# GpSimd's subtractions in parts of 256 columns, and attention scores with their sign turned

### Which function is being tuned?

```python
# even layer: latent attention, and sliding window with a sink per head
s = where(mask, q @ k.T * 96 ** -0.5, -inf);  p = softmax(s)          # 8 heads
s = q @ k.T * 64 ** -0.5 - slopes * dist                              # 8 heads
m = maximum(max(s), sink);  p = exp(s - m)
p = p / (sum(p) + exp(sink - m))
# odd layer: 16 heads with forget gates
s = q @ k.T * 64 ** -0.5 + log_cum[t] - log_cum[s];  p = softmax(where(mask, s, -inf))
# both: x + (o * silu(gate)) @ w_out
```

### What was edited?

GpSimd's subtraction of one piece (two rows of 512 columns, or one row of 768 or 1024) is issued as parts of 256 columns; the piece is marked as ready after its last part. The reduction over scores multiplies them by minus the scale, adds the bias tables as before and keeps the minimum; that minimum is used as the exponential's bias, with ScalarE's scale -1. Without a sink or shift the separate negation is gone. With a sink, a maximum and a negation become one instruction. With a shift, an addition and a negating instruction become two instructions of the second kind. The columns that held the maxima are no longer allocated.

```diff
     def lo_piece(lane, key, c):
         lane.wait_ge(("hi", key, c))
-        lane.e.tensor_tensor(lo[:, c:c + step, :], place[key][:, c:c + step, :], hi[:, c:c + step, :].bitcast(F32),
-                             ALU.subtract).then_inc(*lane.mark(*[("split", key, n) for n in range(c, c + step)]))
+        if lane.name == "pool":
+            parts = [(slice(n, n + 1), slice(o, o + 256)) for n in range(c, c + step) for o in range(0, hi.shape[2], 256)]
+        else:
+            parts = [(slice(c, c + step), slice(0, hi.shape[2]))]
+        for k, w in parts:
+            t = lane.e.tensor_tensor(lo[:, k, w], place[key][:, k, w], hi[:, k, w].bitcast(F32), ALU.subtract)
+        t.then_inc(*lane.mark(*[("split", key, n) for n in range(c, c + step)]))
...
-    def largest(dve, a, step, n, r, p, mx, nm, cols, bias, scale, lower=None, shift=None):
+    def largest(dve, a, step, n, r, p, nm, cols, bias, scale, lower=None, shift=None):
...
-            t = dve.e.tensor_tensor_reduce(p[:, c], PS[:, b, c], bias(h), scale, -3.0e38, ALU.add, ALU.max, mx[:, i_:i_ + 1])
-        dve.settle(t, out_of((a, "s", n, r)))
+            t = dve.e.tensor_tensor_reduce(p[:, c], PS[:, b, c], bias(h), -scale, 3.0e38, ALU.add, ALU.min, nm[:, i_:i_ + 1])
         if lower is not None:
-            dve.settle(dve.e.tensor_tensor(nm[:, cols], mx[:, cols], lower, ALU.max))
-            dve.settle(dve.e.tensor_scalar(nm[:, cols], nm[:, cols], -1.0, None, ALU.mult), (a, "nm", n, r))
+            dve.settle(t, out_of((a, "s", n, r)))
+            dve.settle(dve.e.scalar_tensor_tensor(out=nm[:, cols], in0=lower, scalar=-1.0, in1=nm[:, cols], op0=ALU.mult,
+                                                  op1=ALU.min), (a, "nm", n, r))
             dve.e.tensor_tensor(esk[:, cols], lower, nm[:, cols], ALU.add).then_inc(*dve.mark((a, "sink", n, r)))
         elif shift is not None:
-            dve.settle(dve.e.tensor_tensor(nm[:, cols], mx[:, cols], shift, ALU.add))
-            dve.e.scalar_tensor_tensor(out=nm[:, cols], in0=nm[:, cols], scalar=-1.0, in1=shift, op0=ALU.mult,
+            dve.settle(t, out_of((a, "s", n, r)))
+            dve.settle(dve.e.scalar_tensor_tensor(out=nm[:, cols], in0=nm[:, cols], scalar=1.0, in1=shift, op0=ALU.mult,
+                                                  op1=ALU.subtract))
+            dve.e.scalar_tensor_tensor(out=nm[:, cols], in0=nm[:, cols], scalar=1.0, in1=shift, op0=ALU.mult,
                                        op1=ALU.add).then_inc(*dve.mark((a, "nm", n, r)))
         else:
-            dve.e.tensor_scalar(nm[:, cols], mx[:, cols], -1.0, None, ALU.mult).then_inc(*dve.mark((a, "nm", n, r)))
+            t.then_inc(*dve.mark(out_of((a, "s", n, r)), (a, "nm", n, r)))
...
-            t = act.e.activation(p[:, c], p[:, c], ACT.Exp, bias=nm[:, i_:i_ + 1], accum_out=sm[:, i_:i_ + 1])
+            t = act.e.activation(p[:, c], p[:, c], ACT.Exp, bias=nm[:, i_:i_ + 1], scale=-1.0, accum_out=sm[:, i_:i_ + 1])
```

More of the change, by code:

```diff
@@ L418, in body @@
     OT = (regr(6144, 8, 256), extra(2048, 8))
-    mx2, nm2, sm2 = [col(16) for _ in range(3)]
-    mx3, nm3, sm3 = mx1, nm1, sm1
+    nm2, sm2 = [col(16) for _ in range(2)]
+    nm3, sm3 = nm1, sm1
     esk = col(16)
@@ L432, in body @@
     OT3 = (regr(10752, 8, 256), extra(2048, 8))
-    mx4, nm4, sm4 = [reg(15360 + 32 * i, 32) for i in range(3)]
+    nm4, sm4 = [reg(15360 + 32 * i, 32) for i in range(2)]
     g2b = reg(4096, D)
@@ L1668, in dve_program @@
                     if step["part"] == "mla":
-                        largest(dve, "e", step, n, r, p, mx2, nm2, columns(step, r, 8), lambda h: cmask[:, 256 - nk:256],
+                        largest(dve, "e", step, n, r, p, nm2, columns(step, r, 8), lambda h: cmask[:, 256 - nk:256],
                                 96.0 ** -0.5)
                     else:
-                        largest(dve, "e", step, n, r, p, mx3, nm3, columns(step, r, 8), lambda h: BIA[:, h, 256 - nk:256],
+                        largest(dve, "e", step, n, r, p, nm3, columns(step, r, 8), lambda h: BIA[:, h, 256 - nk:256],
                                 0.125, lower=sinkb[:, hs[0]:hs[-1] + 1:2])
@@ L1785, in dve_program @@
                     hs = step["heads"][r]
-                    largest(dve, "o", step, n, r, A3_PB[(2 * n + r) % 4], mx4, nm4, columns(step, r, 16),
+                    largest(dve, "o", step, n, r, A3_PB[(2 * n + r) % 4], nm4, columns(step, r, 16),
                             lambda h: cmask[:, 256 - nk:256], 0.125, shift=fl[:, step["i"], hs[0]:hs[-1] + 1:2])
```

### What did one profiled run look like?

The page is one execution under the profiler, slowest core; times in us unless marked ns, Lnnn a source line. Parts: engine busy times, 40 slices in busy tenths (PEclk is TensorE's granted clock), DMA queues, the critical chain, the costliest instruction groups (busy, mean ns, idle before and its releaser), DMA issues.

```text
span 1391.1 us, 15218 instructions
## 1 busy us (share of the span) xinstructions
PE 993.2 (71%) x6623; PEld 511.7 (37%) x6623; DVE 408.8 (29%) x966; ACT 239.8 (17%) x483; POOL 81.8 (6%) x74
## 2 busy tenths in 40 slices
PE   4998987666675665756656566656556789899987
PEld 3865842212121111111111111111111588799875
DVE  4756421011011100101011010110101467785584
ACT  3534210000000000000000000000000355543452
POOL 1300000000020000000000000000000053200020
PEclk9999899789787888788788877887877798999998
DMA  9996789999999999999999999999999451144311
GB/s 399 380 371 235 325 354 429 427 428 427 428 426 428 429 428 428 425 429 428 428 428 427 427 428 428 427 428 429 425 428 429 183 220 62 61 182 175 133 57 46
DMA packets 34771, 482.47 MB, mean 347 GB/s; under 512 B 3854, under 2 KB 3856, under 8 KB 5520
## 3 DMA queue, kind: packets, MB, share of 16 engines
q1 hardware_dynamic: 34240, 479.92, 82.4%
q10 hardware_dynamic: 288, 1.05, 0.2%
q0 software_dynamic: 176, 0.53, 0.1%
HBM read 480.43 MB, written 1.05 MB: 346 GB/s over the span
## 4 chain that ended last, share of the span: by engine, by line
DMA 57%; PE 32%; DVE 5%; ACT 3%; issue 1%; POOL 1%; SPq 0%; POOLq 0%; DVEq 0%; ACTq 0%
DMA ring<-in_t_w 53%; PE PS L502 7%; PE PS L490 6%; PE PS L1000 5%; PE PS L1046 3%; DMA ring<-in_t_e_a 2%; DMA ring<-in_t_mod 2%; ACT S L615 2%; PE PS L681 1%; PE PS L479 1%; PE PS L799 1%; PE PS L777 1%; PE PS L582 1%; POOL RR L460 1%; DVE S L596 1%
## 5 line engine op out<-in xcount | busy, mean ns | idle before, releaser
L1000 PE MATMUL PS<-ring,S 128*32 128x512 f32 x2016 | 317.0, 761 | 216.8 <-DMA ring<-in_t_w 214.3
L1046 PE MATMUL PS<-ring,S 128*32 128x512 f32 x1008 | 171.8, 816 | 103.3 <-DMA ring<-in_t_w 94.4
L1000 PEld LDWEIGHTS PS<-ring,S 128*32 128x32 f32 x2016 | 61.9, 125 | 449.6 <-DMA ring<-in_t_w 334.4
L508 DVE COPY S<-PS 128x512 f32<-128x512 f32 (+2 forms) x47 | 32.1, 683 | 310.3 <-PE PS L1046 291.3
L502 PE MATMUL PS<-SR,RR 128*128 128x256 f32 x736 | 117.4, 285 | 1.2 <-DVE ab L1432 0.9
L1046 PEld LDWEIGHTS PS<-ring,S 128*32 128x32 f32 x1008 | 33.7, 131 | 224.3 <-DMA ring<-in_t_w 147.5
L502 PEld LDWEIGHTS PS<-SR,RR 128*128 128x128 f32 x736 | 103.7, 189 | 2.5 <-DVE ab L1432 1.2
L454 ACT ACTIVATE RR<-ring 128x1024 fp32r<-128x1024 f32 (+3 forms) x95 | 89.5, 1005 | 38.4 <-DMA ring<-in_t_e_a 18.0
L1548 DVE TENSOR_SCALAR S<-PS,KC 128x256 f32<-128x256 f32 x16 | 7.7, 484 | 280.4 <-PE PS L1030 280.4
L510 ACT ACTIVATE S<-PS 128x512 f32<-128x512 f32 (+2 forms) x50 | 27.9, 568 | 343.1 <-PE PS L479 338.2
L460 DVE TENSOR_TENSOR RR<-ring,RR 128x1024 fp32r<-128x1024 f32 (+2 forms) x76 | 84.2, 1155 | 8.5 <-ACT RR L454 8.5
(11 more groups left out here) (311 smaller groups left out, 962.2 us busy)
## 6 DMA issues: line engine op xcount, KB each, us to landing
ring<-in_t_w SPq DMA_DIRECT2D x189, 2048.0 KB, 31.3
ring<-in_t_mod SPq DMA_DIRECT2D x12, 2048.0 KB, 13.0
ring<-in_t_out SPq DMA_DIRECT2D x6, 2048.0 KB, 8.0
S<-in_t_w SPq DMA_DIRECT2D x3, 2048.0 KB, 12.1
ring<-in_t_e_g SPq DMA_DIRECT2D x2, 2048.0 KB, 7.8
ring<-in_t_o_q SPq DMA_DIRECT2D x2, 2048.0 KB, 8.0
ring<-in_t_o_k SPq DMA_DIRECT2D x2, 2048.0 KB, 8.8
ring<-in_t_o_v SPq DMA_DIRECT2D x2, 2048.0 KB, 8.4
```

Source lines behind the costliest of these rows:

```text
L508: lane.e.tensor_copy(dst, src).then_inc(*lane.mark(out_of(key), *names))
L1000: m = pe.e.matmul(PS[32 * j:32 * j + 32, b, :], expert_rows(2 * k + kk, e_, e_ + 1), place[name, e_, k][:, kk, 512 * j:512 * j + 512], sta ...
L1046: m = pe.e.matmul(PS[q:q + 32, b, :], HT[e_ % 2][:, 128 * s + 32 * j:128 * s + 32 * j + 32], place["w2", e_, j][:, s, 512 * dh:512 * dh + ...
```

### How fast was the old version?

| | |
|---|---|
| profiled execution, its own time | 1392.85 us |
| its span, first to last instruction | 1391.1 us |
| mean granted TensorE clock, share of full | 0.860 |
| TensorE busy | 993.2 us, 71% |
| VectorE busy | 408.8 us, 29%, 966 instructions |
| ScalarE busy | 239.8 us, 17% |
| GpSimd busy | 81.8 us, 6%, 74 instructions |
| chain that ended last: transfers / TensorE / VectorE / ScalarE / GpSimd | 57 / 32 / 5 / 3 / 1% |

### What was predicted before the run?

The prediction took the last 300 us as bound by attention's serial chain of VectorE, ScalarE and TensorE. 3.9 + 0.5 + 3.2 - 1.8 = 5.8 us gained, nearly all reaching the end, gave 1386.5 us, range 1383.5 to 1390.0.

### What happened to the run time?

The edit hardly moved the run time (-0.27%).

The changed kernel takes 1387.69 us (median of 10 runs) against 1392.45 us (10 runs of the kernel before beside them): ratio 0.9973, 95% interval 0.9964 to 0.9982, that is 3.8 us less, with 2.5 to 5.0 us in the interval. The prediction was 1386.5 us.

What follows compares the result with a forecast made beforehand.

Steps and rivals of the forecast that it cites:

- negations that GpSimd held in latent attention: Latent attention's chain: removing negations that cost 1.65 and 2.29 us where they met GpSimd gains 3.9 us.
- other negations: Single negations elsewhere in the same attention: removing them gives about 0.5 us more.
- two held steps of the odd layer: Later attention: held small instructions each keep up to 0.7 us, saving about 1.6 us per step, 3.2 us in all.
- GpSimd's extra instructions: First gate's low parts, TensorE waiting: four parts take 2.83 us instead of 2.39, four pieces on the chain, 1.8 us added.
- reading of the hold: Attention: VectorE's tiny SBUF instructions get a shared path only between two GpSimd instructions; one 128x2 instruction took 2.31 us.
- The prediction's rival: On the chain, twelve extra GpSimd instructions at about 0.9 us each add 10.8 us: 1395.5 us; chance of slower 0.06.

### Why was the prediction right, and which terms of its sum were not?

The time came out 1.2 us above the forecast of 1386.5 us and inside its range, 1383.5 to 1390.0. The forecast added up four terms: 3.9 us for negations that GpSimd held in latent attention, 0.5 us for other negations, 3.2 us for two held steps of the odd layer, less 1.8 us for GpSimd's extra instructions. Its reading of the hold and its last term were right. The first three were mis-sized, one of them too small, and the range, which reached from 2.3 to 8.8 us of gain, was wide enough to hold what was left: that the time fell inside it is in part luck.

The main cause of the 3.8 us is the turned sign, which leaves fewer small VectorE instructions between the reduction over scores and the exponential. With the sign turned and GpSimd's instructions left whole, the kernel took 1388.38 us, ratio 0.9970 (0.9960 to 0.9980), as much as the whole change (0.9973). With GpSimd's parts of 256 columns alone it took 1391.43 us, ratio 0.9993 (0.9983 to 1.0003): what the parts give back, they spend again. With the sign alone the sliding-window steps got 1.61 us shorter and the latent ones 1.39 us.

**The hold itself: right.** The prediction read VectorE's slow 128x2 instructions as waiting for GpSimd's instruction to end. When the changed kernel's GpSimd subtracted only one column of each piece during the attentions, the odd layer's 128x2 instructions took 161 ns instead of 366 and 408 ns on average, and the kernel 1384.31 us. The Trainium skill states this in "SBUF — State Buffer", section "Who interferes with whom": VectorE and GpSimd share one pair of SBUF ports under an exclusive lock, a VectorE instruction with two SBUF inputs or in a two-port mode contends with a GpSimd instruction that reads SBUF, and the one that comes second is blocked until the first ends. The traces agree: in the kernel before, the 128x2 addition that took 0.66 us ended 0.04 us after GpSimd's instruction (half of the 4.74 us that two of them took).

**The removed negation in latent attention, 3.9 us: too large.** The prediction took the held durations of the negation (1.65 and 2.29 us) as gained in full. From the first reduction of latent attention to its first one over 128 columns the kernel got only 1.99 us faster (16.73 to 14.74 us), and with the sign alone 1.39 us. The steps move earlier, and the division of the probabilities, a later VectorE instruction that GpSimd holds too, runs into GpSimd in place of the negation: two divisions took 2.57 us with the sign alone, and 1.58 and 1.35 us in the changed kernel, against 0.62 us when free. With GpSimd nearly idle the same stretch took 13.57 us: without any hold, of the negation or of the division, it gives 3.16 us.

**The single negations elsewhere in the even layer, 0.5 us: too small.** Read as covering the sliding-window steps, this term was 1.1 us short; read as the latent negations alone, it left those steps out of the sum. From their first reduction to the first of latent attention, a stretch in which GpSimd works only in the last 1.4 us before the change, they got 1.61 us shorter (20.29 to 18.68 us): in all four kernels with the turned sign (the changed one, the sign alone, and the changed one with the first gate whole or with GpSimd nearly idle), and not with the parts alone (20.27 us). Of this, 0.60 us lie ahead of the first products with the values, where three negations of 0.2 us each are gone from the chain. The other 1.01 us lie behind them. There TensorE alone filled the chain before the change, at a lower clock; how much of the 1.01 us is the clock, no run separates. The products with the values of the first of these steps in the two traces, before and after (the number in brackets is TensorE's idle time ahead of them):

```profile
1167.76 1.09 PE L582 MATMUL PS<-S 128*64 128x128 f32 x16 [1.95 <-DVE S L630]
```

```profile
1169.40 1.09 PE L588 MATMUL PS<-S 128*64 128x128 f32 x16 [1.34 <-DVE S L639]
```

Busy time by stretches right behind, before and after (PEclk is the third number from the end, 1.00 being 2.4 GHz and 0.50 being 1.2 GHz):

```profile
1168.00:1170.00 2.00, 2.00 (x22) 1.66 (x20) 1.30 (x4) 0.60 (x1) 0.00 (x0) 0.71 0.84 360
1170.00:1172.00 2.00, 2.00 (x10) 1.35 (x8) 1.68 (x7) 0.00 (x0) 0.00 (x0) 0.50 0.99 426
```

```profile
1170.00:1172.00 2.00, 2.00 (x22) 1.45 (x19) 1.33 (x4) 0.60 (x1) 0.00 (x0) 1.00 0.85 336
1172.00:1174.00 2.00, 2.00 (x19) 2.00 (x19) 1.93 (x11) 0.85 (x3) 0.00 (x0) 1.00 1.02 434
```

After an idle time of 1.95 us the granted clock fell to 0.50, and in the second of these stretches TensorE did 10 products instead of 19; after 1.34 us it stayed at 1.00. With the parts alone the idle time was 1.97 us and the clock fell to 0.50 as well; in the other three kernels with the turned sign it was 1.34 to 1.38 us and the clock stayed. The prediction counted the instructions and not what TensorE's clock does behind its wait.

**The odd layer's two held steps, 3.2 us: much too large.** From TensorE's products with the values ahead of these two steps to those behind them the kernel got 1.14 us faster (17.43 to 16.29 us). The prediction shrank each hold to the length of a part, but took the number of held instructions as fixed. Before, in the first of these steps, GpSimd's two long instructions held the first group's two additions (0.66 and 2.31 us). They were over 4.74 us after their start; the second group's additions came 5.5 us after that start, and ran free and under ScalarE's exponentials. With the shorter holds the second group's additions come already 3.6 us after GpSimd's start, and GpSimd works for 5.59 us, as each of its six extra instructions adds some 0.14 us. So all four additions of a step are held, 0.39 to 0.67 us each, and the second group's are on the chain. With GpSimd nearly idle the stretch was another 3.42 us shorter (12.87 us): that is what the parts leave.

**The cost of the parts, 1.8 us: right.** GpSimd's four pieces of the first gate, for which TensorE waits, took 11.56 instead of 9.82 us; twelve more instructions cost 1.74 us, 0.145 us each, as the durations of the two sizes in the kernel before gave it (768 columns 1831 ns, 1024 columns 2393 ns). The prediction's rival, 0.9 us for each and a slower kernel, is out. With these four pieces left whole in the changed kernel they took 9.80 us, and the kernel 1387.05 us; in time that is not told apart from the whole change.

The four terms as the traces have them, the sliding-window steps put under the second: 1.99 + 1.61 + 1.14 - 1.74 = 3.0 us, where the prediction had 3.9 + 0.5 + 3.2 - 1.8 = 5.8; measured 3.8 us with 2.5 to 5.0 in its interval.

### What carries over to other kernels?

When an instruction is slow because it waits for another engine's instruction to end, removing it can save less than its hold, as a later instruction may be held in its place: ask what will run into the other engine next, and count the instructions that come while it works. Splitting the holder shortens each hold, but lets more instructions be held and lengthens the holder; leave it whole where another engine waits for its end and nothing on the chain contends. A few tenths off a wait of TensorE can be worth more than themselves when the clock falls behind that wait: here 0.60 us ahead of TensorE's products went with 1.01 us behind them.

### What was not expected of the hardware?

- Not every small VectorE instruction on SBUF is held. In the changed kernel reciprocals of 128x2 took 0.15 and 0.16 us while GpSimd's parts ran (six of them from 1180.66 us on, 4.33 us in all), and the divisions right behind them, two of 128x256 each, took 1.58 and 1.35 us instead of 0.62.
- GpSimd loses next to nothing to the small instructions that get in between: its eight parts in an odd step, of 0.72 to 0.74 us each, started 0.69 to 0.70 us apart whether or not VectorE got one in. Each of the four small additions waited for the end of the part that was running, none for two. Beside larger VectorE instructions GpSimd does lose time: two starts in the first gate lay 0.87 and 0.89 us apart, with VectorE's additions of 128x256 beside them.
- The granted clock of TensorE fell from 1.00 to 0.50 behind idle times of 1.95 and 1.97 us and not behind 1.34 to 1.38 us at the same place of the program, in one execution of each kernel. Falls at other places (behind the odd layer's second held step in the kernel before, with the sign alone and with the first gate whole, not in the other three kernels) were not traced to one part of the change, and stay open.
